# Reordered small products, exponents and weight splits in an encoder of attention, recurrence and four feed-forward blocks

## The chip, the cores and the metric

One core of a Trainium2 chip runs the whole program. Five engines work in parallel, each through its own list of instructions in order: TensorE (in the profile PE, its weight loads PEld), VectorE (DVE), ScalarE (ACT), GpSimd (POOL) and SyncE (SP), which issues most of the DMA transfers. They wait for each other by semaphores. The metric is the time of one execution on the device in microseconds; lower is better. All times below are microseconds unless marked.

## The reference

The input is 256 tokens of 1024 features in float32. Sixteen learned meta tokens are put in front, which makes L = 272, and are dropped at the end. Two layers follow, one with attention and one with a recurrent block, and each of the two mixers stands between two half-step feed-forward blocks, so that the order is FFN 0, attention, FFN 1, FFN 2, recurrent block, FFN 3. Every block is wrapped in a norm on both sides:

```python
def swiglu(x, w_in, w_out):
    h = x @ w_in
    return (jax.nn.silu(h[..., :D_FF]) * h[..., D_FF:]) @ w_out        # D_FF = 2816

# attention: 16 query heads and 4 key heads of 64
qkv = x @ w_qkv
q = apply_rope(rms_norm(q, q_gain), cos, sin) * (HEAD_DIM ** -0.5)
k = apply_rope(rms_norm(k, k_gain), cos, sin)
o = softmax(q k^T) v ; return o @ w_o

# recurrent block: 4 blocks of 256 channels, two directions
u = x @ w_in ; gate = gelu(u[..., :1024]) ; xc = conv(u[..., 1024:])
r, i = sigmoid(xc @ gate_w + gate_b)                     # per block and direction
log_a = -8.0 * r * softplus(-lam) ; a = exp(log_a)
b = sqrt(-expm1(2.0 * log_a)) * i * xc
h = scan(a, b) forward + scan(a, b) backward
return (h * gate) @ w_out
```

## The kernel before, in words

Activations lie with the feature on the partition and the token along the row, so a product is a 128 x 128 tile of weights against 272 columns (256 from the recurrent block's output on, where the meta tokens are no longer wanted). To keep float32's accuracy out of a faster number format, a weight is split in a high part `wh` (a copy by ScalarE, `high`, L1022) and a low part `wl = raw - wh` (VectorE, `low`, L1461), the activations likewise in `xh`, `xl`, and a product is three matmuls into one PSUM bank: wl by xh, wh by xl, wh by xh (`product`, L487 to L489; `chunk` does the same for several tiles). The last stages multiply in plain float32 instead (`exact`, L920).

Weights come in units of sixteen tiles, 1 MB each, through four slots of `raw`, `wh` and `wl`. SyncE loads unit u+4 into its slot when unit u has been split (`w_ready`), so the place of a `low` in VectorE's list sets both when TensorE may use a unit and when a transfer starts.

The order of work is written out by hand, one list for each engine. For TensorE the main products stand in loops over feature tiles m or t and input chunks k (KC = 8), and small products are put between two k of a main tile, with semaphores to say when their inputs are there:

- `mean_of_h` (L542) sums the squares of a row of tokens into a mean for a norm; `spread_r` (L535) spreads the root of it over 128 partitions. Between the two stand a root by ScalarE (L1042) and a reciprocal by VectorE (L1472). After the second, VectorE copies the result to `r` (L1476) and scales with it every feed-forward product (`up_scaled`, L1556 and L1557), which frees the PSUM bank for a later tile.
- In the QKV stage (L840 on) tiles t = 4 to QKT-1 of the query and key products are interleaved with the heads' norms and rotations: `norm_for_queries` (L741, L744), `mean_and_rotation(t)`, which is `head_means` (L754 for the first tiles, L758 and L761 for the later) and `rotate` (L768, L769), and `spread_scale` (L535). VectorE scales what a head mean gives (L1680, `hq`) in order with the low parts of the next units. `head_means(1)` reads what was scaled by the result of `norm_for_queries`.
- In attention, `turn` (L806, tile `flipped`) transposes probabilities through PSUM banks, whose rotation `turning()` plans ahead: step s is divided in a half j and an index q, and takes bank pair (0,1) or (1,2).
- In a projection (`projection`, VectorE L1661 on) each output tile's squares are summed by VectorE (`add_squares`, L1484), the sum goes through a last product on TensorE (tile `acc`), then a reciprocal root, and `residual` adds the result to h together with GpSimd (L1992). Low parts for the next stage are put between.

In the recurrent block (`recurrent`, ScalarE's list L1359 on) the four blocks n = 0 to 3 each need: gates, a sigmoid of the gate products out of PSUM (L1321), `tangents` (L1330), `gelu` (L1350), `exponents` (L1339) and roots (L1345). Sigmoid, gelu, exponent and root need other function tables of ScalarE; a table load stands ahead of each change (ACT_TABLE_LOAD). VectorE makes decays of the exponents (L1846, L1848), inputs (L1854), the scans (L1860) and the output of the block (L1893, L1897), which is the input `tmp` of TensorE's output product. TensorE takes this output product (`ROUT_PLAN`, L920, `bank<-tmp,rout_*`) block by block, then the sum of squares (`acc`) and `residual(4)`. The last feed-forward block, FFN 3, follows (`gates_ahead`, L595 on): it starts with two tiles for all gate weights ahead of the up weights.

## Time and profile before

| | us |
|---|---|
| three timed runs | 1056.44, 1056.52, 1057.91 (median 1056.52) |
| the profiled execution, whole | 1058.14 |
| its span, first to last instruction | 1056.4 |
| mean clock granted to TensorE in it | 0.997 of full speed |
| instructions | 20432 |

The span is the time between the first and the last instruction that the profiler saw; the execution's own time is longer by what lies around it. "Busy" of an engine is the sum of its instructions' times, the clock 1.00 is 2.4 GHz. A timeline row stands for one or several like instructions in a row: start, busy time, engine, line, operation, output and inputs with their shape, how many, and in square brackets the idle time ahead of it with what ended it.

### The profile page before, as it was taken

The numbers are of one execution on the slowest core, as the hardware profiler recorded it, in microseconds if no ns is written. First come the engines' busy times: TensorE is split into PE (matmuls) and PEld (weight loads), VectorE is DVE, ScalarE is ACT, GpSimd is POOL, SyncE is SP. The second block draws the span as 40 slices with busy tenths as digits, with TensorE's granted clock in tenths as the row PEclk, the third lists the DMA queues.
The fourth block names the chain that finished last, engine by engine and source line by source line (L and its number), as shares of the span: only waits on it lengthen the run. The fifth ranks groups of instructions, "written<-read, shape, count | busy, mean of one in ns | idle before, by whom it ended". The sixth has DMA issues, their size and how long they took to land. (4 is left out here: it accounts for less than half of the span.)

```text
span 1056.4 us, 20432 instructions
## 1 busy us (share of the span) xinstructions
PE 1042.7 (99%) x8314; PEld 1015.2 (96%) x8314; DVE 699.6 (66%) x1016; ACT 556.1 (53%) x814; POOL 82.2 (8%) x76
## 2 busy tenths in 40 slices
PE   9999999999999999999999999999999999999997
PEld 8999999999889999999999999999999999999986
DVE  6766655478868866665487666554888677676652
ACT  6554454467776544444455444444578764544641
POOL 0000000018004000003000000030024120000000
PEclk9999999999999999999999999999999999999999
DMA  9654446635105355435736445457246425646531
GB/s 308 209 183 159 153 146 195 224 119 171 43 1 160 121 190 189 158 111 190 234 124 199 160 159 162 144 188 227 78 142 217 160 83 184 214 159 227 182 129 40
DMA packets 161198, 170.14 MB, mean 161 GB/s; under 512 B 3312, under 2 KB 154152, under 8 KB 161128
## 3 DMA queue, kind: packets, MB, share of 16 engines
q1 hardware_dynamic: 160744, 168.70, 49.4%
q8 instruction: 50, 0.82, 0.3%
q0 software_dynamic: 96, 0.28, 0.1%
q10 hardware_dynamic: 288, 0.18, 0.1%
q14 instruction: 20, 0.16, 0.0%
HBM read 167.82 MB, written 1.05 MB: 160 GB/s over the span
## 5 line engine op out<-in xcount | busy, mean ns | idle before, releaser
L1461 DVE TENSOR_TENSOR wl<-raw,wh 128x2048 fp32r<-128x2048 f32 (+2 forms) x164 | 341.3, 2102 | 142.8 <-ACT wh L1022 142.5
L487 PE MATMUL bank<-xh,wl 128*128 128x272 f32 (+1 forms) x1492 | 431.8, 289 | 1.6 <-DVE tmp L1557 1.6
L489 PE MATMUL bank<-xh,wh 128*128 128x272 f32 (+1 forms) x1492 | 428.5, 287 | 0.0
L488 PE MATMUL bank<-xl,wh 128*128 128x272 f32 (+1 forms) x1492 | 427.0, 286 | 0.0
L1022 ACT ACTIVATE wh<-raw 128x2048 fp32r<-128x2048 f32 (+2 forms) x164 | 282.2, 1745 | 105.2 <-PE bank L489 82.0
L487 PEld LDWEIGHTS bank<-xh,wl 128*128 128x128 f32 x1492 | 281.1, 188 | 3.4 <-DVE tmp L1557 1.9
L489 PEld LDWEIGHTS bank<-xh,wh 128*128 128x128 f32 x1492 | 281.1, 188 | 0.0
L488 PEld LDWEIGHTS bank<-xl,wh 128*128 128x128 f32 x1492 | 281.0, 188 | 0.0
L488 PE MATMUL bank<-al,wh 128*128 128x272 f32 x528 | 152.2, 288 | 0.0
L487 PE MATMUL bank<-ah,wl 128*128 128x272 f32 x528 | 152.2, 288 | 0.0
L489 PE MATMUL bank<-ah,wh 128*128 128x272 f32 x528 | 151.4, 287 | 0.0
L1092 ACT ACTIVATE tmp<-tmp 128x272 f32<-128x272 f32 (+1 forms) x88 | 37.5, 427 | 208.8 <-DVE tmp L1556 208.6
L488 PEld LDWEIGHTS bank<-al,wh 128*128 128x128 f32 x528 | 99.3, 188 | 0.0
L489 PEld LDWEIGHTS bank<-ah,wh 128*128 128x128 f32 x528 | 99.2, 188 | 0.0
L487 PEld LDWEIGHTS bank<-ah,wl 128*128 128x128 f32 x528 | 99.2, 188 | 0.0
L1575 DVE TENSOR_TENSOR al<-tmp,ah 128x272 f32 (+3 forms) x88 | 38.2, 438 | 51.6 <-ACT ah L1097 51.1
L1992 POOL TENSOR_TENSOR h<-h,root 128x272 f32<-128x272 f32 (+1 forms) x32 | 35.4, 1140 | 423.5 <-DVE root L1493 423.5
L1556 DVE TENSOR_TENSOR tmp<-bank,r 128x272 f32<-128x272 f32 (+1 forms) x88 | 38.0, 432 | 44.9 <-PE bank L489 44.8
L1097 ACT ACTIVATE ah<-tmp 128x272 f32 (+3 forms) x88 | 37.4, 429 | 47.7 <-DVE tmp L1565 47.7
L1565 DVE TENSOR_TENSOR tmp<-tmp 128x272 f32<-128x272 f32 (+1 forms) x88 | 38.1, 437 | 14.4 <-ACT tmp L1092 12.3
L508 PE MATMUL bank<-xh,wl 128*128 128x272 f32 (+1 forms) x172 | 44.9, 289 | 0.8 <-ACT xh L1028 0.5
L509 PE MATMUL bank<-xh,wh 128*128 128x272 f32 (+1 forms) x172 | 44.5, 287 | 0.0
(208 smaller groups left out, 1165.4 us busy)
## 6 DMA issues: line engine op xcount, KB each, us to landing
raw<-in_ffn_w_in SPq DMA_DIRECT2D x87, 1024.0 KB, 5.3
raw<-in_ffn_w_out SPq DMA_DIRECT2D x24, 768.0 KB, 4.8
raw<-in_ffn_w_out SPq DMA_DIRECT2D x24, 640.0 KB, 4.3
raw<-in_ffn_w_out SPq DMA_DIRECT2D x10, 1024.0 KB, 5.1
raw<-in_rec_w_in SPq DMA_DIRECT2D x8, 1024.0 KB, 5.5
raw<-in_attn_w_qkv SPq DMA_DIRECT2D x6, 1024.0 KB, 5.2
raw<-in_attn_w_o SPq DMA_DIRECT2D x4, 1024.0 KB, 5.6
raw<-in_rec_gate_w SPq DMA_DIRECT2D x16, 256.0 KB, 5.0
```

Source lines behind the costliest of these rows:

```text
L487: pe.matmul(dst, b, mh, start=first, stop=False)
L488: pe.matmul(dst, a, ml, start=False, stop=False)
L489: return pe.matmul(dst, a, mh, start=False, stop=last)
L508: pe.matmul(dst, b, xh[:, k, t0:L], start=k == 0, stop=False)
L509: pe.matmul(dst, a, xh[:, k, t0:L], start=False, stop=False)
L1022: act.activation(wh[:, slot(u), 0:kn * 256], raw[:, slot(u), 0:kn * 256], ACT.Copy).then_inc(wh_ready, units)
L1092: act.activation(sl[:, b, t0:L], gp[:, b, t0:L], ACT.Silu).then_inc(silu_done, 1)
L1097: act.activation(ah[:, m, t0:L] if isinstance(it, int) else ah[:, bass.ds(4 * it + m, 1), t0:L].rearrange("p a l -> p (a l)"), aa[:, b, t0 ...
L1461: dve.tensor_tensor(wl[:, slot(u), 0:kn * 256], w, wh[:, slot(u), 0:kn * 256].bitcast(F32), ALU.subtract).then_inc(w_ready, units)
L1556: dve.tensor_tensor(gp[:, b, t0:L], bank[banks[0]][:, t0:L], r[:, t0:L], ALU.mult).then_inc(gate_scaled, 1)
L1565: dve.tensor_tensor(aa[:, b, t0:L], sl[:, b, t0:L], up[:, b, t0:L], ALU.mult).then_inc(a_full, 1)
L1575: dve.tensor_tensor(d, aa[:, b, t0:L], s, ALU.subtract).then_inc(a_ready, 1)
```

## The change

Seven places are edited. In `turning()` the two bank pairs change places in the second half. In the first feed-forward block the mean product goes from behind (part 0, k 7) to behind (part 1, k 1), the spread product from (1, 2) to (1, 5). In the last one both go forward by nine matmuls. In the QKV stage the small products, which stood at ten places, stand at five. On ScalarE the exponents of block 2 move from ahead of the gates of block 3 to behind gelu 2, directly ahead of the exponents of block 3. In the recurrent output product, the split of the unit `U_FFN[3] + 2` is cut in two halves: ScalarE makes two copies, signalled by a new semaphore `third_half` and by `wh_ready`; VectorE makes the first half's low part ahead of the seventh square sum and only the second half's in the residual. In attention's projection on VectorE the third low part goes from ahead to behind the seventh square sum.

```diff
@@ -92,7 +92,7 @@
         if q == 0:
             used = [(0, min(last, key=lambda b: last[b]))]
         else:
-            banks = ((0, 1), (1, 2))[q % 2]
+            banks = ((0, 1), (1, 2))[(q + j) % 2]
             used = sorted(enumerate(banks), key=lambda eb: last[eb[1]])
         plan.append([(e, b, last[b]) for e, b in used])
         for e, b in used:
@@ -298,7 +298,7 @@
         vec_ready = sem("vec_ready")
         norm_q_sum, norm_q_root, norm_q_ready, shift_ready, rest_doubled = (sem(n) for n in (
             "norm_q_sum", "norm_q_root", "norm_q_ready", "shift_ready", "rest_doubled"))
-        s_vin, wh_half, w_half = (sem(n) for n in ("norm_gains_landed", "wh_half", "w_half"))
+        s_vin, wh_half, w_half, third_half = (sem(n) for n in ("norm_gains_landed", "wh_half", "w_half", "third_half"))
 
 
         landed_at, count = [], [0] * WEIGHT_SLOTS
@@ -579,9 +579,9 @@
                         for k in range(KC):
                             last = product(bank[banks[part]][:, t0:L], u + part, 2 * k + m,
                                            xh[:, k, t0:L], xl[:, k, t0:L], k == 0, k == KC - 1)
-                            if f == f0 + 2 and (part, k) == ((0, 2) if n else (0, 7)):
+                            if f == f0 + 2 and (part, k) == ((0, 2) if n else (1, 1)):
                                 mean_of_h(X_OF_FFN[n])
-                            if f == f0 + 2 and (part, k) == ((0, 6) if n else (1, 2)):
+                            if f == f0 + 2 and (part, k) == ((0, 6) if n else (1, 5)):
                                 spread_r(X_OF_FFN[n])
                     last.then_inc(gu_done, 1)
 
@@ -601,9 +601,9 @@
                             for k in range(KC):
                                 last = product(bank[ffn_banks(m, n)[part]][:, t0:L], u0 + 2 + part, 2 * k + m - 2,
                                                xh[:, k, t0:L], xl[:, k, t0:L], k == 0, k == KC - 1)
-                                if (part, m, k) == (0, 3, 3):
+                                if (part, m, k) == (0, 3, 0):
                                     mean_of_h(X_OF_FFN[n])
-                                if (part, m, k) == (1, 2, 0):
+                                if (part, m, k) == (0, 3, 5):
                                     spread_r(X_OF_FFN[n])
                             if part:
                                 last.then_inc(gu_done, 1)
@@ -844,28 +844,22 @@
                         if k == KC - 1:
                             last.then_inc(qk_done, 1)
                         if t == 4:
-                            if k == 1:
+                            if k == 3:
                                 mean_of_h(1)
-                            if k == 3:
                                 mean_and_rotation(0)
-                            if k == 5:
+                            if k == 6:
                                 norm_for_queries()
-                            if k == 7:
                                 mean_and_rotation(1)
                         if t == 5:
-                            if k == 1:
+                            if k == 2:
                                 spread_scale(0)
-                            if k == 2:
                                 mean_and_rotation(2)
-                            if k == 4:
+                            if k == 5:
                                 mean_and_rotation(3)
-                            if k == 6:
                                 spread_scale(1)
-                        if t == 6:
-                            if k == 2:
-                                mean_and_rotation(4)
-                            if k == 6:
-                                mean_and_rotation(5)
+                        if t == 6 and k == 4:
+                            mean_and_rotation(4)
+                            mean_and_rotation(5)
                         if t > 6 and k == 3:
                             mean_and_rotation(t - 1)
                         if t == QKT - 1 and k == 6:
@@ -1371,11 +1365,11 @@
                 tangents(2)
                 gelu(0)
                 gelu(1)
-                exponents(2)
                 load_table(ACT.Sigmoid)
                 gates(3)
                 tangents(3)
                 gelu(2)
+                exponents(2)
                 exponents(3)
                 load_table(ACT.Sqrt)
                 input_scale(2)
@@ -1394,7 +1388,11 @@
                     act.activation(sqb[:, m % 2, t0:L], rout_dst(m), ACT.Square).then_inc(sq_ready, 1)
                     act.activation(mg[:, m, t0:L], rout_dst(m), ACT.Copy, scale=vec_a[:, g:g + 1]).then_inc(mg_ready, 1)
                     if m == 5:
-                        high(U_FFN[3] + 2, 0, KC, (proj_done, 8 * 4 + 4))
+                        u = U_FFN[3] + 2
+                        act.wait_ge(landed[slot(u)], landed_at[u])
+                        act.wait_ge(proj_done, 8 * 4 + 4)
+                        act.activation(wh[:, slot(u), 0:KC * P], raw[:, slot(u), 0:KC * P], ACT.Copy).then_inc(third_half, 1)
+                        act.activation(wh[:, slot(u), KC * P:], raw[:, slot(u), KC * P:], ACT.Copy).then_inc(wh_ready, 1)
                 root_of_projection(4)
 
 
@@ -1514,7 +1512,10 @@
                         low_x(n, c - 1)
                 low_x(n, KC - 1)
                 if n == 5:
-                    low(U_FFN[3] + 2, 0)
+                    u = U_FFN[3] + 2
+                    dve.wait_ge(wh_ready, u + 1)
+                    dve.tensor_tensor(wl[:, slot(u), KC * P:], raw[:, slot(u), KC * P:], wh[:, slot(u), KC * P:].bitcast(F32),
+                                      ALU.subtract).then_inc(w_ready, 1)
                 sum_squares(n)
 
             def sum_squares(n):
@@ -1663,9 +1664,11 @@
                     add_squares(pj, 2 * g)
                     if g < 3:
                         add_squares(pj, 2 * g + 1)
+                    if g < 2:
                         low(u0 + g + 4, 0)
                     if g == 0:
                         invert_root(pj)
+                low(u0 + 6, 0)
                 residual(pj)
 
             def attention():
@@ -1900,7 +1903,11 @@
 
             def recurrent_out():
                 invert_root(4)
+                u = U_FFN[3] + 2
                 for m in range(7):
+                    if m == 6:
+                        dve.wait_ge(third_half, 1)
+                        dve.tensor_tensor(wl[:, slot(u), 0:KC * P], raw[:, slot(u), 0:KC * P], wh[:, slot(u), 0:KC * P].bitcast(F32), ALU.subtract)
                     add_squares(4, m)
                 residual(4)
```

## Rows read from the trace of the kernel before

**Rows 1.** First part of the page: busy time of each engine, its share, instructions.
```profile
PE 1042.7 (99%) x8314; PEld 1015.2 (96%) x8314; DVE 699.6 (66%) x1016; ACT 556.1 (53%) x814; POOL 82.2 (8%) x76
```

**Rows 2.** Waits of TensorE: tile, line, released by: total us, times, longest us.
```profile
PE bank L487 <- DVE tmp L1557: 1.6, 1, 1.6
...
PE bank L920 <- DVE acc L1484: 0.3, 1, 0.3
PE flipped L806 <- ACT pt L1290: 0.2, 1, 0.2
```

**Rows 3.** Timeline of TensorE, gates to recurrent output: start, duration, instruction, [idle before, releaser].
```profile
810.10 3.87 PE L920 MATMUL bank<-xc,raw 128*128 128x136 f32 x32
...
816.04 5.64 PE L920 MATMUL bank<-xc,raw 128*128 128x136 f32 x32 [2.07 <-ACT gr L1321]
...
841.49 3.74 PE L920 MATMUL bank<-tmp,rout_w 128*128 128x128 f32 x32
...
850.42 5.52 PE L920 MATMUL bank<-tmp,rout_x 128*128 128x128 f32 x48
855.78 0.67 PE L920 MATMUL bank<-acc,cst 128*128 128x128 f32 x4
```

**Rows 4.** Timeline of TensorE, first FFN.
```profile
28.08 0.67 PE L542 MATMUL bank<-cst,hacc 128*96 128x1 f32 x6 [0.73 <-DVE hacc L1529]
...
29.83 0.81 PE L535 MATMUL bank<-cst,rc_pre 96*128 96x96 f32 x6
...
32.38 0.29 PE L487 MATMUL bank<-xh,wl 128*128 128x272 f32 x1
```

**Rows 5.** Windows: stretch, us, busy us of PE, PEld, DVE, ACT, POOL, clock, DMA, GB/s.
```profile
818.00:820.00 2.00, 2.00 (x11) 2.00 (x10) 0.00 (x0) 0.49 (x1) 0.52 (x1) 0.50 0.00 0
896.00:900.00 4.00, 2.71 (x22) 2.71 (x23) 3.04 (x8) 1.25 (x3) 0.00 (x0) 1.00 1.04 349
```

**Rows 6.** Timeline of VectorE, first FFN.
```profile
30.67 0.44 DVE L1476 COPY r<-bank 128x272 f32<-128x272 f32 x1 [1.50 <-PE bank L535]
...
31.66 0.43 DVE L1557 TENSOR_TENSOR tmp<-bank,r 128x272 f32<-128x272 f32 x1
```

**Rows 7.** Timeline of TensorE, QKV stage.
```profile
233.47 0.24 PE L744 MATMUL bank<-cst,hrest 128*32 128x1 f32 x8
...
234.78 0.64 PE L754 MATMUL bank<-cst,tmp 128*96 128x2 f32 x6
```

**Rows 8.** Timeline of VectorE, QKV stage.
```profile
244.28 0.16 DVE L1680 TENSOR_TENSOR hq<-bank,rsq_q 128x4 f32<-128x4 f32 x1
...
261.91 0.16 DVE L1680 TENSOR_TENSOR hq<-bank,rsq_q 128x5 f32<-128x5 f32 x1 [0.17 <-PE bank L761]
```

**Rows 9.** Timeline of VectorE, attention's projection.
```profile
329.26 2.77 DVE L1461 TENSOR_TENSOR wl<-raw,wh 128x2048 fp32r<-128x2048 f32 x1 [0.75 <-ACT wh L1022]
```

**Rows 10.** Timeline of ScalarE, recurrent block and its output product.
```profile
811.05 1.28 ACT L1339 ACT_TABLE_LOAD   x1
812.35 1.76 ACT L1339 ACTIVATE gr<-gr,c 128x272 f32<-128x272 f32 x4
...
827.26 1.76 ACT L1339 ACTIVATE gr<-gr,c 128x272 f32<-128x272 f32 x4
...
853.04 1.91 ACT L1022 ACTIVATE wh<-raw 128x2048 fp32r<-128x2048 f32 x1
```

**Rows 11.** Timeline of VectorE, recurrent block to last FFN.
```profile
828.23 0.72 DVE L1846 SCALAR_TENSOR_TENSOR gw<-gr,gw 128x544 f32<-128x544 f32 x1 [0.41 <-ACT gr L1339]
...
842.05 0.69 DVE L1897 TENSOR_TENSOR tmp<-tmp,mg 128x512 f32<-128x512 f32 x1
842.66 4.48 DVE L1461 TENSOR_TENSOR wl<-raw,wh 128x2048 fp32r<-128x2048 f32 x2
...
849.25 0.70 DVE L1484 TENSOR_TENSOR acc<-acc,sqb 128x256 f32<-128x256 f32 x1 [0.16 <-ACT sqb L1394]
...
896.82 0.41 DVE L1557 TENSOR_TENSOR tmp<-bank,r 128x256 f32<-128x256 f32 x1
```

## The prediction

> **What bounds the kernel now.** I read the engine totals first. TensorE is busy 99% of the span, VectorE 66%, ScalarE 53% [rows 1]. So the sum is one of TensorE's pauses: an edit counts where it makes or removes one, and the first question at each place is what its pauses were waiting for. The TensorE waits, grouped by line and releaser, and the timeline of each place answer it: the list of pauses that the change touches is short. 1.6 for an up-scaling near 897, 0.3 ahead of an accumulating product, 0.2 at a turn [rows 2], 2.07 at 816.04 [rows 3], 0.73 at 28.08 [rows 4]. Then the windows, for the granted clock [rows 5]. It is 0.50 (1.2 of 2.4 GHz) after 818 and 1.00 after the wait of 1.6 near 897 [rows 5]; ahead of the 0.50 TensorE had waited 2.07 for a sigmoid of ScalarE. The 32 gate products behind that wait take 5.64 where the same 32 ahead of it take 3.87 [rows 3]: 1.77 lost. The four times of this kernel stand in two groups, 1056.44 and 1056.52 against 1057.91 and the profiled 1058.14 (span 1056.4 and 1.74 around it). 1058.14 − 1.77 = 1056.4, so I take the profiled run as one with this loss and the median as one without. Against the profile the sum is made; I come back to the median at its end.
>
> **First FFN (mean four, spread five main tiles apart, both later).** The mean product starts at 28.08, after 0.73 of waiting on hacc [rows 4]. Moved behind three more 0.38 triples, it meets hacc at about 28.05: the wait is filled, −0.73 for TensorE. But the spread product then starts four main triples behind the mean, at 28.08 + 0.67 + 12 × 0.122 = 30.21 instead of 29.83, and VectorE's copy r (30.67, directly behind it) and the up-scaling that waits for it move by the same +0.38 [rows 4, 6]. The next tile begins at 32.38, released at 31.66 + 0.43 = 32.09 with about 0.3 to spare. After the change TensorE arrives at 32.38 − 0.73 = 31.65 and is released at 32.09 + 0.38 = 32.47, with a weight load of some 0.1 in the open: 32.6. Term +0.25; bounds 0 (arrival sets it and nothing is exposed) and +0.4. −0.73 needs r to be no later, which its order excludes.
>
> **QKV stage (eleven small groups at ten places, now five).** Every switch between 272-column products and products of one or two columns costs TensorE some 0.03; five joins save 0.2 at most. Two joins put a product right behind the one that it depends on. The query norm product ends at 233.47 + 0.24 = 233.71 and the next head mean begins at 234.78 [rows 7]: 1.07 in which ScalarE takes a root and VectorE three steps, and which six main products, 6 × 0.125 = 0.75, cover now. Adjacent, they cover nothing: +0.7. In tile 6 the group of head 4 goes two k later, 6 × 0.125 = +0.75, and with the 0.7 minus what joins save VectorE's step behind it, hq at 244.28 [rows 8], slips by 1.33. VectorE's next gap in this stage is the 0.17 ahead of 261.91 [rows 8], so nothing there takes the slip up: the low parts behind it are later, and with them ScalarE's roots and high parts and the head means of the tiles that follow. If TensorE is later by the same 1.33, none of it is a second loss. Value +1.33; bounds −0.2 (both covered by queued work) and +1.6 (the joins save nothing and a load shows).
>
> **Turn.** In the second half every second pair of banks is exchanged; the turn that waited 0.23 for the placing of its own predecessor [rows 2] then writes a bank freed one step earlier. What is late next is VectorE's normalising, 0.1 behind. −0.1; bounds −0.3 and 0.
>
> **Attention's projection.** VectorE's low part at 329.26 takes 2.77 and stands ahead of the sum of squares that TensorE waits 0.35 for [rows 2, 9]. Moved behind one more square sum (0.44), it starts some 1.6 later than the 329.26, when the squares of the next tile are there, and ends near 333.7, still ahead of the residual that waits for the last tile. The wait and the 0.08 of weight load that it lays open go: −0.43; bounds −0.45 and −0.2 (the square of the last tile is next late).
>
> **Gates.** At 811.05 ScalarE loads the exponent table, 1.28, takes four exponents of block 2 at 812.35, 1.76 [rows 10], loads the sigmoid table, and only then takes the first sigmoid of block 3, which frees a PSUM bank for TensorE. With the exponents behind gelu 2 the sigmoid table's load stands at 811.05 and the sigmoid ends at 811.05 + 1.28 + 0.1 + 0.49 = 812.9, before TensorE wants the bank at 816.04 − 2.07 = 813.97, and neither the 2.07 nor the 1.77 at half clock occurs: TensorE is through these products at 813.97 + 3.87 = 817.84 instead of 816.04 + 5.64 = 821.68, and with 0.2 of weight load that the wait had laid open this is −4.0.
> What that brings is decided at the far end. ScalarE's exponents of block 3, at 827.26 now [rows 10], would start at 823.26, but those of block 2 stand in front, 1.76 more: they end at 826.8 against 829.0. VectorE, which had block 2's decays behind it and waited 0.41 for block 3's at 828.23 (four steps of 0.72, to 831.1 [rows 11]), must do both: block 2's four from 824.2 to 827.1, one step of 0.7, block 3's four to 830.6. From there its scans run without a gap, so the last output is at 842.2 and not at 842.74 (= 842.05 + 0.69 [rows 11]): 0.5 earlier, not 4.0. Block 3's output lies 4.1 ahead of it (two scan pairs of 1.34 and two steps of 0.7), at 838.1; TensorE, 4.0 early at 841.49 − 4.0 = 837.5 [rows 3], waits 0.6 for it and ends its main products 3.3 early, at 850.42 + 5.52 − 3.3 = 852.7. VectorE has two low parts (4.48) and a reciprocal before the square sums that begin to wait for ScalarE at 849.25; they follow each other every 0.87, 0.70 long beside GpSimd [rows 11], and come 0.5 early too.
> The high part that is split is 1.91 of ScalarE at 853.04 [rows 10]; that copy waits for a product of TensorE and then starts near 851.9 in halves of 0.95, so VectorE's half low starts at 852.8 and takes 1.14 (a quarter of 4.48) to 1.7, ahead of the seventh square sum and 0.9 more. TensorE's accumulating product moves from 855.78 [rows 3] to about 855.5, while its main products end at about 853: an idle stretch of 2.5. Term −0.25; bounds −1.4 (chain and half low both short) and +0.6 (half low 1.7 and the chain unchanged).
>
> The Trainium skill ("ScalarE: Activation LUTs", What ACT_TABLE_LOAD costs) gives a switch of table 1.28 for the load and 1.38 for a drain. In the trace the load takes 1.28 and the exponent starts 1.30 after its start [rows 10], so here the drain is not seen. By the page the gates' term would be +2.55; by the row it is −0.25, and the row decides.
>
> **Last FFN.** Mean and spread go nine products forward, 9 × 0.118 = 1.06. TensorE's 1.6 before 897.29 waits for VectorE's up-scaling at 896.82 [rows 2, 11], which stands in a chain started by that spread: 1.6 − 1.06 = 0.54 left. −1.06; bounds −1.6 and 0. The half low that leaves the residual saves 1.1 of VectorE that limits nothing.
>
> **Sum.** +0.25 + 1.33 − 0.1 − 0.43 − 0.25 − 1.06 = −0.26, against the profiled 1058.14: 1057.9. Against the median, 1056.52, this is +1.4, since its runs don't have the 1.77 that the change would have saved. The likeliest time is 1057.9, its own range 1056.9 to 1058.6. A measurement of this kernel tells 0.2%, 2.1, from no change, so the limits are 1054.4 and 1058.6.
>
> **Rivals.**
> A pause ends in half clock: the 2.5 idle at 853 to 855.5 is longer than the 2.07 which was followed by 0.50. For it: that wait. Against it: 1.6 wasn't followed by one [rows 5], and the pause lies between other shapes. It decides if TensorE stands still longer than 2.07 there. Its price is what the earlier one cost, 1.77: 1059.6. Slower.
> The joined products are covered: small products behind each other meet work in the queue, and the QKV term is −0.2 instead of +1.33: 1056.4. For it: TensorE runs its small products in order with a prefetch of weights. Against: the 1.07 between norm product and head mean is three dependent steps on two other engines.
> The last block isn't late: −4.0 is kept whole. TensorE's accumulating product then comes at 851.8 and the sum is 1057.9 − 3.75 = 1054.1. For it: ScalarE is 53% busy over the span. Against: the wait of 0.41 at 828.23 [rows 11] shows VectorE bound to ScalarE's order there.
> The change doesn't do what it says (exponents stay with their table load): the 2.07 stays, and the time is 1057.9 + 0.25 or within 0.3 of 1058.1.
> A table switch costs more than its load: if every load were followed by 1.4 of nothing, the two loads behind the gates would make the exponents that much later each, +2.8, 1060.7; the row against it is the 1.30 between the load's start and the next instruction's [rows 10]. By the page above this is the rule.
>
> **Chances.** Forecast 0.47, half clock 0.26, covered products 0.10, the chain not late 0.10, no effect 0.05, dearer table switches 0.02. Faster by over 0.2%: the chain not late, mostly, with a part of the covered ones together with it: 0.12. Slower: half clock and dearer switches, all of both, and the upper end of the forecast, 0.07: 0.35. The rest, 0.53, is within. The range 1055.2 to 1059.9 leaves out most of the chain rival and the far ends of the others.
>
> **What would show it.** The wait at 816.04 and its half clock gone, the next product near 817.4; the head mean near 234.8 with a wait of about 0.7; the up-scaling at 32.47 and TensorE waiting for it; the turn and projection waits gone; an idle stretch of 1.2 to 2.5 before the accumulating product near 855.5; the 1.6 down to 0.5. I'm wrong if the accumulating product is before 853, if the QKV stage is not later by over 0.5, or if a new half-clock stretch appears.

## The result: 1058.03, within 0.2% of before, and the profile after

The changed kernel takes 1058.03 in the median of 20 executions (1057.29 to 1060.03); the kernel before, in 20 executions of its own, 1056.42 (1055.99 to 1058.52). The medians differ by 1.61. The ratio of the two kernels is 1.0014, with a 95% interval of 1.0008 to 1.0020: it is slower, and by less than the 0.2% inside which the forecast speaks of no change. The profiled execution took 1059.39, with a span of 1057.6.

The times of both kernels lie in two groups. Before: 14 of 20 at 1055.99 to 1057.02, six at 1057.91 to 1058.52. After: 11 at 1057.29 to 1058.12, nine at 1059.14 to 1060.03. In the changed kernel's upper group the mean clock is 0.997, in its lower one 0.999 (in the runs below 0.995 to 0.998 and, mostly, 0.999 or 1.0), and each trace from an upper group shows a stretch of 3 to 4 at half clock. I call them executions with and without half clock below; that half clock is what parts every execution of the two groups is an inference from the traces and the mean clocks, as only one execution of each kernel has a trace.

First the waits of TensorE in the changed kernel (line numbers are its own: L914 is L920 of before, L487 the same, L1482 is L1484):

```profile
PE bank L914 <- DVE acc L1482: 2.2, 1, 2.2
...
PE bank L487 <- DVE tmp L1558: 1.4, 2, 0.7
PE bank L754 <- DVE hs L1679: 1.1, 1, 1.1
...
PE flipped L806 <- DVE prow L1769: 0.5, 1, 0.5
PE bank L758 <- ACT tmp L1205: 0.5, 1, 0.5
```

The wait for the gates' sigmoid is gone, and in its place stands one of 2.2 ahead of the accumulating product [rows 2, 3]. The wait of 1.1 before a head mean is new. The timeline of TensorE has each in its place:

```profile
28.60 0.59 PE L542 MATMUL bank<-cst,hacc 128*96 128x1 f32 x6
30.64 0.81 PE L535 MATMUL bank<-cst,rc_pre 96*128 96x96 f32 x6
...
32.96 0.39 PE L487 MATMUL bank<-xh,wl 128*128 128x272 f32 x1 [0.73 <-DVE tmp L1558]
...
235.78 0.64 PE L754 MATMUL bank<-cst,tmp 128*96 128x2 f32 x6 [1.06 <-DVE hs L1679]
...
811.80 7.58 PE L914 MATMUL bank<-xc,raw 128*128 128x136 f32 x64
...
857.05 1.13 PE L914 MATMUL bank<-acc,cst 128*128 128x128 f32 x4 [2.20 <-DVE acc L1482]
...
898.60 0.38 PE L487 MATMUL bank<-xh,wl 128*128 128x256 f32 x1 [0.69 <-DVE tmp L1558]
```

The 64 gate products of block 3 now run through in 7.58; before they took 3.87, a wait and 5.64 [rows 3]. Then the windows of one microsecond, for the clock:

```profile
857.00:858.00 1.00, 0.95 (x5) 0.95 (x6) 0.00 (x0) 0.00 (x0) 0.58 (x1) 0.59 0.00 0
858.00:859.00 1.00, 1.00 (x6) 1.00 (x6) 0.00 (x0) 0.00 (x0) 0.00 (x0) 0.50 0.00 0
```

The half clock of before at 818 [rows 5] is gone, and there is one at 857, behind the new pause. VectorE's timeline tells why the pause is there:

```profile
843.09 0.69 DVE L1900 TENSOR_TENSOR tmp<-tmp,mg 128x512 f32<-128x512 f32 x1
843.70 4.49 DVE L1459 TENSOR_TENSOR wl<-raw,wh 128x2048 fp32r<-128x2048 f32 x2
848.10 1.75 DVE L1491 RECIPROCAL root<-root 128x256 f32<-128x256 f32 x1
849.76 4.70 DVE L1482 TENSOR_TENSOR acc<-acc,sqb 128x256 f32<-128x256 f32 x6
854.60 1.53 DVE L1910 TENSOR_TENSOR wl<-raw,wh 128x1024 fp32r<-128x1024 f32 x1
856.06 0.94 DVE L1482 TENSOR_TENSOR acc<-acc,sqb 128x256 f32<-128x256 f32 x1
859.59 0.43 DVE L1502 TENSOR_TENSOR h<-h,root 128x256 f32<-128x256 f32 x1 [2.59 <-ACT root L1057]
```

From 843.09 to 857.00 VectorE is never idle: the last output comes 1.04 later than the 842.05 of before [rows 11], although TensorE is through its gates 2.3 earlier, and the two low parts, the reciprocal, the square sums and the half low stand in one queue. Directly behind it VectorE idles for 2.59. TensorE's own way there costs a part too: it waits 0.4 for block 3's output and 0.3 for ScalarE's `mg`, so that its main products end 2.8 earlier, set against its start of the stage, and not 4.0.

Where the time went, read as the start of the same TensorE instruction after, less before, at the end of each stage: +0.66 behind the first FFN's pause, 2.01 behind the QKV stage (+1.35), 2.01 behind the turns (0), 1.71 behind attention's projection (−0.30), −2.31 behind the gates (−4.02), +1.27 at the accumulating product (+3.58), 2.36 in the last FFN (+1.1, behind the half clock), 1.30 behind its last pause (−1.06). I call this difference the offset below.

### The profile page after: what moved, and what is told of

Its sections match the earlier page's. It is cut to its first block and busy times, and to the rows that moved or that the text cites. A ratio compares the mean times of both kernels' runs of the same rounds, so it can differ in the third digit from the quotient of the medians.

```text
span 1057.6 us, 20433 instructions
## 1 busy us (share of the span) xinstructions
PE 1043.0 (99%) x8314; PEld 1016.2 (96%) x8314; DVE 699.5 (66%) x1017; ACT 555.2 (52%) x814; POOL 84.0 (8%) x76
## 5 line engine op out<-in xcount | busy, mean ns | idle before, releaser
L487 PE MATMUL bank<-xh,wl 128*128 128x272 f32 (+1 forms) x1492 | 431.4, 289 | 1.4 <-DVE tmp L1558 1.4
L1459 DVE TENSOR_TENSOR wl<-raw,wh 128x2048 fp32r<-128x2048 f32 (+3 forms) x163 | 339.2, 2102 | 141.4 <-ACT wh L1016 141.1
L1016 ACT ACTIVATE wh<-raw 128x2048 fp32r<-128x2048 f32 (+3 forms) x163 | 280.3, 1744 | 104.6 <-PE bank L489 82.1
L487 PEld LDWEIGHTS bank<-xh,wl 128*128 128x128 f32 x1492 | 281.1, 188 | 3.2 <-DVE tmp L1558 1.9
L487 PE MATMUL bank<-ah,wl 128*128 128x272 f32 x528 | 152.2, 288 | 0.0
L487 PEld LDWEIGHTS bank<-ah,wl 128*128 128x128 f32 x528 | 99.2, 188 | 0.0
```

The costliest lines, as they stand in the source:

```text
L487: pe.matmul(dst, b, mh, start=first, stop=False)
L1016: act.activation(wh[:, slot(u), 0:kn * 256], raw[:, slot(u), 0:kn * 256], ACT.Copy).then_inc(wh_ready, units)
L1459: dve.tensor_tensor(wl[:, slot(u), 0:kn * 256], w, wh[:, slot(u), 0:kn * 256].bitcast(F32), ALU.subtract).then_inc(w_ready, units)
```

## The experiments

"Upper" and "lower" are the two groups of times. Each kernel is compared with executions of the kernel before of its own session, and their median moves with the share that fell in the upper group: 1057.22 with 16 of 32 there (the first four runs: exponents, QKV grouping, eight products, unit's split), 1056.37 with 11 of 27 (the four small edits, the norm product apart, the second low part, what paid), 1056.47 with nine of 21 (exponents and split, the change without the QKV grouping, nine products further). The lower group of before has its median at 1056.2 to 1056.3 in all, so lower is best compared with lower.

**The exponents alone.** On ScalarE:

```diff
-                exponents(2)
                 load_table(ACT.Sigmoid)
                 gates(3)
                 tangents(3)
                 gelu(2)
+                exponents(2)
                 exponents(3)
```

> The kernel before with one edit: the exponents of block 2 stand behind gelu 2. Theory (the last block's chain on ScalarE and VectorE is late and takes back what TensorE gains at the gates): the wait of 2.07 at 816 and the half clock behind it are gone, the gate products end about 817.8, but TensorE waits some 0.6 for block 3's output and 1 to 2 ahead of the accumulating product, which comes at 854.0 to 855.3 of the span (855.78 before in a run with the half clock, so about 854.0 in one without). Time 1056.3 to 1057.6, median near 1056.9, where before has 1056.4. Rival (the gain is kept): accumulating product near 851.8, time near 1052.7. If the pause ahead of the accumulating product is over 2, a part of the executions shows half clock behind it and is 1 to 1.8 longer.

Measured: 1056.99 in the median of 11 (1056.83 to 1058.20), ratio 0.9999 (0.9990 to 1.0008). Nine are at 1056.83 to 1057.53, 0.7 above before's lower group (1055.70 to 1056.89), two near 1058.1. Before, 16 of 32 executions were in the upper group. TensorE, then VectorE:

```profile
854.82 0.71 PE L920 MATMUL bank<-acc,cst 128*128 128x128 f32 x4 [1.91 <-DVE acc L1484]
```

```profile
823.97 0.73 DVE L1846 SCALAR_TENSOR_TENSOR gw<-gr,gw 128x544 f32<-128x544 f32 x1 [12.85 <-ACT gr L1339]
...
853.78 0.99 DVE L1484 TENSOR_TENSOR acc<-acc,sqb 128x256 f32<-128x256 f32 x1 [1.25 <-ACT sqb L1394]
```

TensorE's offset goes from −0.25 ahead of the last gates to −4.26 behind them, 4.0 won, and is −0.96 at the accumulating product, 0.7 left. VectorE waits 12.85 for exponents that once were there early. So the gain isn't kept; against a run of before without half clock (accumulating product near 854.0) the edit alone costs 0.7, and two of 11 executions are in the upper group where half of before's are.

**The QKV grouping alone.**

In short, as the places in the loops:

```diff
-   t 4: k 1, k 3, k 5, k 7;  t 5: k 1, k 2, k 4, k 6;  t 6: k 2, k 6
+   t 4: k 3 (mean, head 0), k 6 (norm, head 1);  t 5: k 2, k 5 (two each);  t 6: k 4 (heads 4 and 5)
```

> The kernel before with one edit: the small products of the QKV stage at five places. Theory (the norm product and the head mean behind it are adjacent and nothing covers the 1.06 between them; head 4's group comes later and VectorE has no slack): +1.35 against before, median 1057.8; TensorE waits 1.06 for hs ahead of L754 and 0.5 for the head mean of L758 near 258. Rival (covered, and the joins save switches): −0.2 to 0, median 1056.3. In both the half clock behind the gates stays as often as before, since nothing changed there.

Measured: 1060.68 (1059.09 to 1061.00), ratio 1.0029 (1.0019 to 1.0038), where before had 1057.22 in the same comparison: far more than expected. Four lie at 1059.09 to 1059.49, six at 1060.67 to 1061.00. The trace bears out the size of the term: the offset goes from 0.04 ahead of the stage to 1.40 behind it, with the wait named.

```profile
235.15 0.64 PE L754 MATMUL bank<-cst,tmp 128*96 128x2 f32 x6 [1.06 <-DVE hs L1670]
```

Its half clock stands behind the gates (818 to 821), as in before. If each of the ten executions had it, the lower four are 1056.2 + 1.35 + 1.75 = 1059.3; and the upper six may have a second one: their mean clock is 0.995 to 0.997, that of the lower four 0.998. The next run shows a place for it.

**Eight products to fill the pause.** The changed kernel with:

```diff
             def mean_of_projection(pj):
 ...
+                if pj == 4:
+                    keep_warm(8, bank[3])
                 pe.wait_ge(acc_step, ACC * pj + ACC)
```

> The changed kernel with eight more keep-warm products (identity by identity into bank 3, 1.9 in all, result not used) ahead of the wait for the accumulating product of the recurrent output, where TensorE stood still for 2.2 and its clock was 0.50 from 857.3 to 860.6. Theory (the pause there is what the half clock follows, and the half clock is what parts the changed kernel's times into 1057.7 and 1059.5): no window at 0.50 in 855 to 865, all executions with a mean clock of 0.999 and times 1057.5 to 1058.1, so a median 0.3 lower than the changed kernel's 1058.03 and no value above 1058.5. Rival (the two groups have another cause, as the start or a chance of the chip): the groups stay, 1057.7 and 1059.5.

Measured: 1058.37 (1057.53 to 1060.67), ratio 1.0013 (1.0004 to 1.0022); seven of 11 at 1057.53 to 1058.44, four at 1059.69 to 1060.67. My expectation that the groups would go failed. The profiled execution is one of the upper group. TensorE in the QKV stage and at the filled pause, and the windows:

```profile
236.08 0.71 PE L756 MATMUL bank<-cst,tmp 128*96 128x2 f32 x6 [1.06 <-DVE hs L1681]
...
856.64 1.95 PE L495 MATMUL bank<-cst 128*128 128x128 f32 x16
859.01 0.71 PE L916 MATMUL bank<-acc,cst 128*128 128x128 f32 x4 [0.42 <-DVE acc L1484]
```

```profile
236.00:237.00 1.00, 0.92 (x7) 0.95 (x8) 0.96 (x3) 0.80 (x3) 0.64 (x1) 0.76 0.66 222
237.00:238.00 1.00, 1.00 (x6) 1.00 (x6) 0.26 (x3) 0.75 (x5) 0.84 (x2) 0.50 1.08 384
...
855.00:865.00 10.00, 9.47 (x82) 9.12 (x81) 7.87 (x15) 7.15 (x17) 4.54 (x5) 1.00 0.06 17
```

In this trace the filled pause has no half clock behind it, which one execution can't prove to be the products' doing: in the changed kernel too more than half of the executions show none. The eight products cost nothing, as the offset changes by −0.41 from the stage's start to the accumulating product, and by −0.43 without them. Half clock follows the pause of 1.06 in the QKV stage, and costs 1.6 there in this execution (the stage ends at an offset of 3.92, against 2.01 in the changed kernel's trace, of which 0.3 is its later start). So the grouping has a second price: a new pause, behind which the clock falls in part of the executions. That is the most likely second half clock of the upper six above, which is not shown, since none of them has a trace.

**The unit's split alone.** ScalarE's two copies and VectorE's two halves as in the change; VectorE's part, shortened:

```diff
                 for m in range(7):
+                    if m == 6:
+                        dve.wait_ge(third_half, 1)
+                        dve.tensor_tensor(wl[first half], raw, wh, ALU.subtract)
                     add_squares(4, m)
```

> The kernel before with one edit: the unit's split cut into halves, VectorE's first half low ahead of the seventh square sum. Theory (VectorE is the bound between 842 and the accumulating product, so each low part put there moves that product): the half low takes 1.5 beside ScalarE and GpSimd and the accumulating product comes 1.2 to 1.5 later; the residual is 1.2 shorter but limits nothing, so the time is +1.2 to +1.5, median 1057.7. The pause of TensorE there is 1.5 and, as the last FFN's 1.6, is not followed by half clock. Rival (the half low lies beside ScalarE's squares and hides): within 0.3 of before.

Measured: 1058.36 (1056.87 to 1058.93), ratio 1.0006 (0.9997 to 1.0015); five at 1056.87 to 1057.76, 0.7 to 1 above before's lower group, six at 1058.36 to 1058.93. TensorE, then VectorE:

```profile
856.59 0.71 PE L920 MATMUL bank<-acc,cst 128*128 128x128 f32 x4 [0.69 <-DVE acc L1488]
```

```profile
854.10 1.57 DVE L1914 TENSOR_TENSOR wl<-raw,wh 128x1024 fp32r<-128x1024 f32 x1 [0.79 <-ACT wh L1400]
855.60 0.94 DVE L1488 TENSOR_TENSOR acc<-acc,sqb 128x256 f32<-128x256 f32 x1
```

The half low takes 1.57, as expected, but stands partly in gaps: the product is only 0.8 later. It was expected to be 1.2 to 1.5 later. The residual it relieves limits nothing: the offset, −0.1 ahead of the gates, is 0.6 at the end, so 0.7 stays.

**The exponents and the split together.** Both edits above on the kernel before.

> The kernel before with the exponents' edit and the unit's split together. Theory (the two share one queue on VectorE: the exponents alone put the accumulating product at 854.8 after a wait of 1.9 with one square sum waiting 1.25 for ScalarE, in which the half low has room; the split then adds only the 0.2 to 0.5 that the gap doesn't hold): 1056.9 + 0.3 = 1057.2 without half clock, and a pause of 2.2 like the changed kernel's, with half clock behind it in some executions, those near 1058.5. Rival (the costs add, +0.75 and +0.7): 1057.7 and 1059.2.

Measured: 1058.45 (1057.27 to 1060.65), ratio 1.0014 (1.0005 to 1.0023); four at 1057.27 to 1057.89, six at 1058.36 to 1058.86, one at 1060.65. The waits of TensorE, and VectorE's timeline:

```profile
PE bank L920 <- DVE acc L1488: 2.6, 2, 2.2
```

```profile
852.68 1.55 DVE L1914 TENSOR_TENSOR wl<-raw,wh 128x1024 fp32r<-128x1024 f32 x1
854.15 0.94 DVE L1488 TENSOR_TENSOR acc<-acc,sqb 128x256 f32<-128x256 f32 x1
```

The square sum ends at 855.1, against 854.8 with the exponents alone: the gap of 1.25 took most of the half low, and they don't add. The pause grows from 1.9 to 2.2, and seven of 11 executions are in the upper group instead of two. The accumulating product is 0.3 later, and that is the smaller part of the 1.5 between the two medians (1058.45 and 1056.99); the larger is the share of the upper group. The one execution at 1060.65 has no trace and stays unexplained.

**The four small edits.** The first FFN, the turns, the projection's low part and the last FFN's mean and spread, nothing else.

> The kernel before with the four small edits alone: the first FFN's mean and spread later, the turns' banks, the projection's low part, the last FFN's mean and spread earlier; the QKV stage, the exponents and the split as before. Theory (each term stands in its own stage and they add): +0.25 (0 to +0.7, read between the first up-scaling and the QKV stage), −0.5 at turns and projection, −1.06 ahead of the up weights of the last FFN, so −1.3 in all: 1055.0 where before without its half clock has 1056.2. Rival (the first FFN's term is +0.66, as it stood in the changed kernel's trace, and the turn gives its gain back): −0.9, 1055.4. The half clock behind the gates is as before.

Measured: 1055.46 (1054.99 to 1057.90), ratio 0.9989 (0.9980 to 0.9998); eight at 1054.99 to 1055.97, three near 1057.8. It is faster than before, by 0.9 in the lower group. TensorE in the first FFN:

```profile
28.18 0.67 PE L542 MATMUL bank<-cst,hacc 128*96 128x1 f32 x6
30.29 0.81 PE L535 MATMUL bank<-cst,rc_pre 96*128 96x96 f32 x6
```

The mean no longer waits for hacc, the spread is 2.11 behind it (1.75 before, [rows 4]), and the offset behind the pause is +0.33, at a start that is 0.09 late. By offsets the turns gave 0, the projection −0.32, and the last FFN −1.06. The lower group's −0.9 less these leaves some +0.5 for the first FFN over all executions.

**QKV grouping with the norm product apart.** Norm behind k 5 and head 1 behind k 7 of tile 4, the rest grouped.

> The kernel before with the QKV stage's grouping of the changed kernel, but the norm product stays behind k 5 and the second head's group behind k 7 of tile 4, with six main products between them. Theory (the 1.35 is 0.7 from the norm product's uncovered chain and 0.6 from the group of head 4 going later): +0.6, TensorE waits 0.3 ahead of that head mean and 0.5 for the head mean of L758 near 258; median 1056.9 to 1058.5 by the half clock's share. Rival (one late chain sets both, so that taking the norm wait away leaves nothing, or leaves all 1.35).

Measured: 1057.05 (1056.68 to 1059.07), ratio 1.0009 (1.0000 to 1.0018); six at 1056.68 to 1057.05, five at 1058.46 to 1059.07. The offset goes from −0.47 ahead of the stage to −0.42 behind this head mean and +0.25 behind the stage: +0.7 in all, of which 0.05 here. The lower group is 0.6 above before's.

```profile
234.37 0.64 PE L754 MATMUL bank<-cst,tmp 128*96 128x2 f32 x6 [0.21 <-DVE hs L1671]
```

Six main products between norm and head mean leave 0.21 of the 1.06 as a wait. Taking the norm's join away gives back 0.65 of the 1.35, and with it goes the pause behind which the clock fell in one trace.

**The changed kernel without the QKV grouping.**

> The changed kernel with the QKV stage as before. Theory (the QKV grouping costs 1.35 by itself, at any start): the lower times of the changed kernel, 1057.7, go to 1056.4, and the half clock behind the norm product's pause is gone; the one ahead of the accumulating product stays, so some executions are at 1057.5 to 1058.2. Rival (later stages took up the 1.35 in part, as VectorE's queue at the gates or at the last block sets the end there): less than 0.7 off.

Measured: 1057.65 (1056.41 to 1058.11), ratio 1.0002 (0.9993 to 1.0011). The two lowest, 1056.41 and 1056.53, stand where expected, 1.3 below the changed kernel's lower group; nine are at 1057.31 to 1058.11 (mean clock 0.997 to 0.998), with half clock at 857 to 861 in the trace. TensorE's wait ahead of the accumulating product is the same:

```profile
PE bank L920 <- DVE acc L1488: 2.2, 1, 2.2
```

So the grouping's 1.35 comes through to the end whole; no later stage takes it up. In the two traces, both with half clock at 857, the ends differ by 1.4 at starts 0.1 apart.

**The second low part behind the square sums.** The changed kernel with:

```diff
                 low(U_FFN[3], 0, KC, 5)
-                low(U_FFN[3] + 1, 0)
 ...
                     add_squares(4, m)
+                low(U_FFN[3] + 1, 0)
                 residual(4)
```

> The changed kernel with one edit: VectorE's low part of the last FFN's second unit (2.24) goes from ahead of the reciprocal to behind the seventh square sum, where VectorE now waits 2.6 for ScalarE's root. Theory (VectorE's 13.4 of queued work from 843.7 to 857.0 sets the accumulating product): that product comes 2.2 earlier, TensorE waits under 0.3 for it, no half clock in 855 to 865, and the low part ends before TensorE's first main product wants the unit: −2.0 against the changed kernel, 1055.7 for executions with no half clock. Rival (the main products then wait for the unit's low part by as much): within 0.5 of 1057.7.

Measured: 1056.67 (1056.30 to 1059.14), ratio 1.0002 (0.9993 to 1.0011): eight at 1056.30 to 1057.13 and three near 1059.0, for which the pause in the QKV stage, still there, is the likely place (not shown: the trace is of the lower group). The lower group gains 1.2 and not 2.0. TensorE, then VectorE:

```profile
854.54 0.71 PE L914 MATMUL bank<-acc,cst 128*128 128x128 f32 x4 [0.52 <-DVE acc L1482]
...
858.70 0.35 PE L508 MATMUL bank<-xh,wl 128*128 128x256 f32 x1 [0.99 <-ACT xh L1022]
```

```profile
854.41 2.81 DVE L1459 TENSOR_TENSOR wl<-raw,wh 128x2048 fp32r<-128x2048 f32 x1
857.14 0.41 DVE L1502 TENSOR_TENSOR h<-h,root 128x256 f32<-128x256 f32 x1
```

The pause ahead of the accumulating product falls from 2.20 to 0.52, and none of the trace's clock below 1.00 is left there. But the low part takes 2.81 in its new place, the residual behind it starts at 857.14, where ScalarE's root is done at 856.12, and TensorE waits 0.99 for its first xh.

**What paid, with two new orders.** The turns' banks, the projection's low part, the last FFN's mean and spread; mean and spread of the first FFN behind (1,1) and (1,3); the second low part as above; the unit's split as before; and on ScalarE:

```diff
-                exponents(2)
                 load_table(ACT.Sigmoid)
                 gates(3)
                 tangents(3)
+                exponents(2)
+                exponents(3)
                 gelu(2)
-                exponents(3)
```

> The kernel before with what paid and two new orders. From the change: the turns' banks, the projection's low part, the last FFN's mean and spread. New: the first FFN's mean behind (1,1) and spread behind (1,3); exponents of block 2 and 3 back to back ahead of gelu 2, one wait earlier than in the changed kernel; the last FFN's second low part behind the seventh square sum. QKV stage and the unit's split as before. Theory: −0.4 first FFN, −0.5, −1.06, and at the gates and the last block −4.0 for the pause (of which −2.2 for an execution with no half clock) less at most 0.5 of wait for block 3's output: 1056.2 − 0.4 − 0.5 − 1.06 − 1.8 = 1052.4, with no group above. Rival (a new late chain takes the last block's gain again): 1054.3.

Measured: 1052.29 (1051.90 to 1053.20, five executions), ratio 0.9954 (0.9940 to 0.9967): 4.1 below before's 1056.37. TensorE and VectorE at the place that the changed kernel lost at:

```profile
851.76 0.67 PE L920 MATMUL bank<-acc,cst 128*128 128x128 f32 x4
```

```profile
822.18 0.73 DVE L1848 SCALAR_TENSOR_TENSOR gw<-gr,gw 128x544 f32<-128x544 f32 x1 [10.91 <-ACT gr L1339]
...
851.59 2.28 DVE L1461 TENSOR_TENSOR wl<-raw,wh 128x2048 fp32r<-128x2048 f32 x1
```

With the exponents one gelu earlier the decays start at 822.18 (823.97 with the exponents alone), and the accumulating product waits for nothing: 4.0 earlier than before, where the offset was −0.1 ahead of the last gates, so the gates' gain is kept almost whole. The low part takes 2.28 here, and the residual starts 0.3 behind the root. The first FFN, with two triples between mean and spread, ends 0.7 better than its start. What the run does not part is the share of each: the exponents' order, the low part's place, and that the unit's split and the QKV grouping of the change are left out.

**Nine products further.** The same with the last FFN's mean behind (0, m 2, k 5) and spread behind (0, m 3, k 2).

> The best version so far (1052.3) with the last FFN's mean and spread another nine products earlier (behind part 0, m 2, k 5 and part 0, m 3, k 2). Theory (the wait of 0.7 ahead of the up weights there still hangs on the spread, hacc is ready 1.2 before the mean, and the reciprocal at 871.14 is ready for a spread at 871.2): −0.7, 1051.6. Rival (the wait hangs on ScalarE's high parts and VectorE's two low parts ahead of the up-scaling, not on the spread): no change, 1052.3.

Measured: 1051.91 (1051.76 to 1052.42, five executions), ratio 0.9952 (0.9939 to 0.9966). Against the version above this is −0.4, no more than the spread of either and measured in another session; but the trace shows the mechanism, for the whole list of TensorE's waits is now:

```profile
PE bank L989 <- DVE pad L1940: 1.8, 1, 1.8
PE bank L508 <- ACT xh L1028: 0.8, 4, 0.2
PE flipped L806 <- DVE prow L1768: 0.5, 1, 0.5
```

The wait for the up-scaling, 1.6 before [rows 2], is gone, and the offset at that place is 0.65 better than in the version above once its earlier start is taken off. It is the fastest kernel that was run, 4.6 below before's 1056.47. The ten executions of the last two kernels form no upper group (the slowest, 1053.20, has its trace above), and neither trace has a clock below 1.00 before TensorE is through; the longest pause between its first FFN and its end is 0.7 in the one and 0.5 in the other.

## Why the prediction was right, and where it wasn't

The forecast, 1057.9, and the measured 1058.03 agree, and so do the sign and the class. The main mechanism is right: what is won at the gates is lost again at the accumulating product, in VectorE's queue, and the QKV grouping is paid in full. But the last sentence names a new stretch of half clock as a sign of being wrong, and it came, in the profiled execution and by the times in nine of 20. Two things were luck. The misses in size partly cancel: the first FFN cost more than forecast, and turn and projection gave less; the accumulating product gave 0.2 more, and another 0.2 is won behind it where no half clock follows. And the median, halfway between the 10th and 11th of the sorted 20 (1057.95 and 1058.12), lies at the top end of the lower group; had two more executions been in the upper group, it would have been near 1059.1, above the forecast's own 1058.6 and over 0.2% slower. Step by step:

- **The median as an execution without half clock.** Right, and it is what put the forecast 1.4 above the median. The study had 100 executions of before; 42 are in the upper group, and the gap is 1.75, as the forecast's 1.77.
- **First FFN, +0.25.** Right for an execution that starts on time, too small over all. With a start 0.09 late (the four small edits) the next tile begins at 32.61, for which the forecast had 32.6, and the offset is 0.33. (The mean moves by two triples, from behind (0, 7) to behind (1, 1), and not by three as the forecast says; its 28.05 fits two.) But TensorE's start varies. In the other four traces with this edit it is 0.28, 0.58, 0.66 and 0.94 late, and the offset behind the pause is 0.30, 0.59, 0.67 and 0.96: it comes through whole. In the five traces with the old order the offset is −0.48 to +0.03 at starts from 0.09 early to 0.55 late. The wait of 0.73 [rows 4] had taken the start's delays up, and after the change nothing does. The forecast saw the wait filled, not that it had been a buffer. Over the executions of the four small edits this makes some +0.5, beyond the bound of +0.4.
- **QKV, +1.33.** Right in size (+1.35) and in its parts: the offset grows by 0.70 at the joined head mean with its wait of 1.06, and by 0.65 behind it, of which 0.45 at the head mean of L758. Its failed step is beside the sum: no chance was given to half clock behind this pause. "It decides if TensorE stands still longer than 2.07" was wrong; half clock followed 1.06 in one trace.
- **Turn, −0.1.** Missed: 0. TensorE is 0.4 earlier at the turn near 292 and loses it again at the next one, which waits 0.5 for VectorE's normalising. The forecast had named it as what is late next, but only 0.1 behind.
- **Projection, −0.43.** Right in mechanism, 0.3 in size: a square ends late next, as named.
- **Gates.** −4.0 was measured as −4.02, and the late chain is as argued. The forecast's times, plus the 1.70 by which the stage began late, are met: the exponents start at 824.96 (823.26 forecast) and end at 828.4 (826.8), the last output ends at 843.8 (842.2), and TensorE loses 0.7 at block 3's output (0.6). The wait of 0.3 for `mg`, with 0.5 lost at it, was not in the forecast; the long pause behind it hid that. The Trainium skill ("ScalarE: Activation LUTs", What ACT_TABLE_LOAD costs) adds a drain of 1.38 to each load of another table. The changed kernel's ScalarE shows none:

```profile
823.66 1.28 ACT L1333 ACT_TABLE_LOAD   x1
824.96 3.41 ACT L1333 ACTIVATE gr<-gr,c 128x272 f32<-128x272 f32 x8
```

  The exponents start 1.30 after their load's start, and the load itself stands directly behind the gelu that ends at 823.64, so the forecast was right to let the row decide.
- **The accumulating product, −0.25.** Measured −0.44 (1.27 − 1.71). The half low was 1.53, in its bounds of 1.14 to 1.7. "An idle stretch of 2.5" was 2.2.
- **Last FFN, −1.06.** Exactly so; 0.69 of wait was left, where 0.54 was forecast.
- **The rival with half clock, 0.26, 1059.6.** The upper group, nine of 20 executions near 1059.6, lies where this rival does, and the profiled one has its half clock at the very pause. The forecast put it as one outcome for the kernel; it is an outcome of each execution, and the median falls on the other side of it. How many of the nine have it there and how many in the QKV stage isn't known. Its price was named as 1.77; behind the accumulating product it is 1.3: the offset rises by 1.1 there (1.27 to 2.36), where it falls by 0.2 in traces without half clock (3.23 to 3.05 with the eight products, −0.96 to −1.15 with the exponents alone).

Against the profiled execution, whose own 1058.14 the sum started from, the changed kernel's 1059.39 is +1.25 and not −0.26. The half clock and what follows it (+1.1), the first FFN with its late start (+0.4), and turn and projection (+0.2), less 0.2 at the accumulating product, make up the 1.5. Had I forecast the mean and not the median, the share of this half clock would have been the step that failed.

What stays open: what decides in which executions a pause is followed by half clock. By kernel, with the pauses of over 1 that TensorE makes between the first FFN and the last, those two left out, the share in the upper group is: 2.07 alone, 42 of 100 (before) and six, three and five of 11 (the unit's split, the four small edits, the norm product apart); 2.20 alone, nine and seven of 11 (without the QKV grouping, exponents and split); 1.91 alone, two of 11 (exponents alone); 1.06 alone (once with a pause filled, once with one shortened), four and three of 11; 1.06 and 2.20, nine of 20; none, none of ten. None of ten without such a pause supports that the half clock comes with them; but the share doesn't simply rise with their length (2.07 and 1.91 are close), and the 1.6 in the last FFN had none behind it in any trace. Why ten of ten executions with the QKV grouping alone (1.06 and 2.07) lie where those with half clock would, was not settled.

## What to carry to other kernels

A stage's gain on the busiest engine counts only from the next place at which that engine waits for another: follow the other engines' queues to there, since here 4.0 won at the gates was 0.4 at the next sum, and it was whole again (4.0) in a kernel with two of ScalarE's and VectorE's steps in another order and the unit not split. Put work into an idle stretch that stands behind the product everyone waits for, not ahead of it. A product that depends on the one before through two other engines needs as much independent work between them as their chain is long; joining such products saves a switch and lays the chain open.

## What was not expected of the hardware

A pause of TensorE of 1.06 was followed by a stretch of over 3 at a granted clock of 0.50 in one trace (236.5 to 240), as those of 2.07 and 2.20 were, each in part of the executions alone. With 1.9 of small products laid into the pause of 2.2, one trace has 1.00 from 855 to 865; whether the products did that, one trace doesn't tell. The price depends on where the half clock falls: 1.7 to 1.8 on gate products, 1.6 in the QKV stage, 1.3 behind the accumulating product.

The first products of the program come at one of two rates. The same 26 products start every 0.21 at first and every 0.11 later, and the step comes after 14 of them in the trace of before and after 17 to 25 of them in the others, though the rows' clock says 1.00 throughout. They take from 4.69 to 5.92, so that the start of the first FFN varies by up to 1.0 between executions.

A clock of 0.50 doesn't always cost time: in the last kernel's trace it is at 0.50 from 1047.6 on, behind TensorE's last product at 1044.7. So an execution's mean clock alone does not say in which group it lies.
